# Expert routing by comparison of all pairs, with GpSimd listing tokens and tiles 1 and 2 transposed beside tile 0's products

**Trace summary.** The page is one execution under the profiler, slowest core; times in us unless marked ns, Lnnn a source line. Parts: engine busy times, 40 slices in busy tenths (PEclk is TensorE's granted clock), DMA queues, the critical chain, the costliest instruction groups (busy, mean ns, idle before and its releaser), DMA issues.

```text
span 984.5 us, 13630 instructions
## 1 busy us (share of the span) xinstructions
PE 914.6 (93%) x4762; PEld 741.7 (75%) x4762; DVE 455.8 (46%) x582; ACT 355.4 (36%) x521; POOL 235.5 (24%) x245
## 2 busy tenths in 40 slices
PE   6998999999999999989899999994699989999995
PEld 5787888888888867646688888873587877788874
DVE  5665221122212113432323332346968797877884
ACT  6854121112111112312322221345236575565652
POOL 0011000000000100000000110120335576877784
PEclk8999999999999999999999999996799999999998
DMA  9983001100110696662000003494368879786722
GB/s 379 379 299 118 22 33 43 43 22 23 43 43 7 238 404 283 271 242 104 4 1 0 1 14 149 163 346 155 92 201 332 332 263 348 247 305 226 268 65 89
DMA packets 42315, 162.34 MB, mean 165 GB/s; under 512 B 11945, under 2 KB 16425, under 8 KB 31736
## 3 DMA queue, kind: packets, MB, share of 16 engines
q1 hardware_dynamic: 25728, 129.32, 35.2%
q0 software_dynamic: 15216, 27.33, 8.0%
q10 hardware_dynamic: 1296, 4.72, 1.2%
HBM read 144.51 MB, written 44.71 MB: 192 GB/s over the span
## 4 chain that ended last, share of the span: by engine, by line
PE 71%; DVE 8%; DMA 8%; issue 5%; ACT 4%; POOL 2%; DVEq 1%; ACTq 1%; SPq 0%; POOLq 0%
PE ps L1637 12%; PE ps L1639 12%; PE ps L1638 12%; PE ps L565 5%; PE ps L567 5%; PE ps L566 5%; DMA acc_rows<-x,idxr 3%; PE ps L1052 3%; DMA t_ring<-in_vc 2%; ACT Wh L1805 2%; DMA x<-acc_rows,idx 2%; DVE Wl L1862 2%; PE ps L548 2%; PE ps L549 2%; PE ps L550 2%
## 5 line engine op out<-in xcount | busy, mean ns | idle before, releaser
L1862 DVE TENSOR_TENSOR Wl<-raw,Wh x45 | 102.8, 2295 | 40.4 <-ACT Wh L1805 40.4
L1805 ACT CAST Wh<-raw x45 | 85.4, 1910 | 14.1 <-issue 11.8
L1637 PE MATMUL ps<-Wh,e_xTh 128*128 (+1 forms) x216 | 87.7, 406 | 1.2 <-DVE e_xTl L1867 1.2
L565 PE MATMUL ps<-f_win_h,f_hTh 128*128 128x512 f32 x216 | 85.9, 398 | 0.6 <-DVE f_hTl L457 0.6
L1638 PE MATMUL ps<-Wl,e_xTh 128*128 (+1 forms) x216 | 85.1, 394 | 0.0
L1639 PE MATMUL ps<-Wh,e_xTl 128*128 (+1 forms) x216 | 84.9, 393 | 0.0
L567 PE MATMUL ps<-f_win_l,f_hTh 128*128 128x512 f32 x216 | 84.3, 390 | 0.0
L566 PE MATMUL ps<-f_win_h,f_hTl 128*128 128x512 f32 x216 | 84.1, 389 | 0.0
L274 POOL TENSOR_SCALAR f_st<-f_st 128x1 f32<-128x1 f32 x20 | 4.3, 217 | 269.9 <-ACT f_junk L354 223.2
L1723 POOL DMA_INDIRECT xg<-h_rows,idx x28 | 45.3, 1620 | 50.6 <-DVE idx L1582 29.2
L1637 PE MATMUL ps<-f_rg_h,f_cTh 128*128 128x512 f32 x144 | 56.7, 394 | 0.0
(11 more groups left out here) (318 smaller groups left out, 2012.4 us busy)
## 6 DMA issues: line engine op xcount, KB each, us to landing
raw<-in_w_e SPq DMA_DIRECT2D x48, 1024.0 KB, 6.9
t_ring<-in_kc SPq DMA_DIRECT2D x8, 1024.0 KB, 12.7
t_ring<-in_vc SPq DMA_DIRECT2D x8, 1024.0 KB, 8.5
f_win_raw<-in_w_in SPq DMA_DIRECT2D x3, 2048.0 KB, 22.7
f_xin<-in_x SPq DMA_DIRECT2D x9, 512.0 KB, 3.6
x_rows<-f_xin SPq DMA_DIRECT2D x9, 512.0 KB, 2.6
acc_rows<-x SPq DMA_DIRECT2D x9, 512.0 KB, 6.0
f_rg_raw<-in_w_out SPq DMA_DIRECT2D x2, 2048.0 KB, 10.1
```

The costliest lines, as they stand in the source:

```text
L565: pe.matmul(ps[:, bank, :], hTh[:, c, :], win_h[i][:, c, :], start=(c == 0), stop=False)
L1637: pe.matmul(out, xh, wh, start=(n == 0), stop=False)
L1805: act.copy(Wh[q][:, ds(off, PIECE)], raw[q][:, ds(off, PIECE)]).then_inc(hi_ok[q], 1)
L1862: dve.tensor_tensor(Wl[q][:, ds(off, PIECE)], raw[q][:, ds(off, PIECE)], Wh[q][:, ds(off, PIECE)].bitcast(F32), ALU.subtract).then_inc(lo_ ...
```

**Old kernel.**

| | us |
|---|---|
| time, median of 3 runs (lowest to highest) | 989.36 (987.19 to 993.08) |
| span of the profiled execution (no other time of it is given) | 984.5 |
| TensorE busy | 914.6 (93%) |
| VectorE busy | 455.8 (46%) |
| ScalarE busy | 355.4 (36%) |
| GpSimd busy | 235.5 (24%) |
| TensorE busy in 672 to 698 us (routing; granted clock 0.54) | 7.01 of 26 |
| TensorE busy in 698 to 711 us (tile 0; granted clock 0.84) | 9.52 of 13 |

**Task.**

```python
def hierarchical_moe(h, ...):
    g_logits = (t @ w_group) + b_group                      # 4 groups
    g_prob = softmax(g_logits); g_idx = argmax(g_logits); g_p = max(g_prob)
    e_logits = ((t @ w_router) + b_router).reshape(-1, 4, 4)
    e_sel = e_logits of the chosen group                    # 4 experts
    top_v, top_i = lax.top_k(e_sel, 2)
    top_w = softmax(top_v) * g_p
    # SwiGLU experts, 16 of 1024 -> 256 -> 1024, weighted by top_w
    a = silu(t @ w_gate[e]) * (t @ w_up[e]) * gate
    y = sum over the two experts of a @ w_down[e]
```

**Patch.** The first expert is chosen as before inside the group; then the two top experts are found by comparing all 16 pairs of the four selected logits and counting, for each, how many lie above it. `An`'s first half (tokens) and the first expert's rests of `Wl` are done by GpSimd. Which of a token's two rows comes second is carried through a fourth set of gate columns instead of through the indices. Tile 1 is transposed ahead of tile 0's products, tile 2 behind them.

```diff
 GpSimd, routing
+        def rest_of_first(q, h):
+            cols = slice(h * FC * D // 2, (h + 1) * FC * D // 2)
+            pool.wait_ge(keep["hi_ok"][q], 1)
+            return pool.tensor_tensor(keep["Wl"][q][:, cols], keep["raw"][q][:, cols], keep["Wh"][q][:, cols].bitcast(F32),
+                                      ALU.subtract)
+        rest_of_first(0, 0)
+        rest_of_first(0, 1).then_inc(keep["lo_ok"][0], 1)
+        rest_of_first(1, 0)
+        pool.wait_ge(A_ok, 1)
+        pool.tensor_tensor(An[:, 0, :, :], A[:, :, :], bcast(nrow, NTILE), ALU.mult).then_inc(nA_ok, 1)
+        rest_of_first(1, 1).then_inc(keep["lo_ok"][1], 1)
 VectorE, routing
-        then(r(m["m1"][:, :], sel[:, :, :], AX_X, ALU.max))
-        first_of(H[:, 0, :, :], sel[:, :, :], m["m1"][:, :], m["k1"][:, :])
-        then(dve.scalar_tensor_tensor(out=sel[:, :, :], in0=H[:, 0, :, :], scalar=-3.0e38, in1=sel[:, :, :], ...
-        then(r(m["m2"][:, :], sel[:, :, :], AX_X, ALU.max))
-        first_of(H[:, 1, :, :], sel[:, :, :], m["m2"][:, :], m["k2"][:, :])
-        then(v(HS[:, :, :], H[:, 0, :, :], H[:, 1, :, :], ALU.add))
-        v(Ms[:, 0:NT, :].rearrange("p t (e g) -> p t e g", g=EG), bcast4(HS[:, :, :], EG), own, ALU.mult).then_inc(M_ok, 1)
+        then(v(prod[:, :, :, :], by_col, by_row, ALU.subtract))
+        then(v(prod[:, :, :, :], prod[:, :, :, :], ties..., ALU.is_gt))
+        then(r(above[:, :, :], prod[:, :, :, :], AX_X, ALU.add))
+        v(by_place(Ms[:, 0:NT, :]), bcast4(above[:, :, :], EG), bound(both), ALU.is_lt).then_inc(M_ok, 1)
+        then(v(one[:, :, :], G1[:, :, :], bcast(halves[:, 1, :], 4), ALU.mult))
+        then(v(by_place(M[:, 0, :, :]), bcast4(above[:, :, :], EG), bound(one), ALU.is_lt))
+        v(M[:, 1, :, :], Ms[:, 0:NT, :], M[:, 0, :, :], ALU.subtract)
...
-        then(dve.tensor_scalar(ta[:, :], pos[:, :], 0.5 - P / 2, 1.0 / P, ALU.add, ALU.mult))
-        then(dve.tensor_scalar(tb[:, :], ta[:, :], WHOLE, None, ALU.add))
+        then(dve.tensor_scalar(tb[:, :], pos[:, :], 1.0 / P, WHOLE, ALU.mult, ALU.add))
...
-        v(An[:, 0, :, :], A[:, :, :], bcast(nrow_b[:, :], NTILE), ALU.mult).then_inc(nA_ok, 1)
...
-        then(dve.tensor_copy(IDXR[:, :], none[:, :]))
-        then(dve.scalar_tensor_tensor(out=none[:, :], in0=sec[:, :], scalar=-LATER * P, in1=none[:, :], ...
-        dve.tensor_copy(IDX[:, :], none[:, :]).then_inc(idx_ok, 1)
+        v(IDX[:, :], val[:, :], none[:, :], ALU.add).then_inc(idx_ok, 1)
...
-        for q in range(3):
-            last = v(G[:, q, :, :], A[:, :, :], bcast(W3[:, q, :], NTILE), ALU.mult)
+        for q in range(4):
+            last = v(G[:, q, :, :], A[:, :, :], bcast(W4[:, q, :], NTILE), ALU.mult)
 GpSimd, experts
         for j in range(XG):
             fetch(j)
+        pool.wait_ge(hi_ok[2], 1)
+        pool.tensor_tensor(Wl[2][:, 0:PIECE], raw[2][:, 0:PIECE], Wh[2][:, 0:PIECE].bitcast(F32), ALU.subtract).then_inc(
+            lo_ok[2], 1)
 ScalarE, experts
         round_xT(0, 0)
+        round_xT(1, 1)
 VectorE, experts
-        rest_of_first(0)
-        rest_of_first(1)
         rest_of_xT(0, 0)
         tables(dve)
-        rest_of_first(2)
+        rest_of_xT(1, 1)
 TensorE, experts
-            if 1 <= s < NTILE - 1:
+            if s != 1 and s < NTILE - 1:
                 turn(s + 1, like + 1)
             gate_up(s, like, *owners[s])
             if s == 0:
                 pe.wait_ge(routed, 1)
...
             if s == 0:
-                turn(1, 1)
+                turn(2, 2)
```

More of the change, by code:

```diff
@@ L51 @@
 NTAB = NTILE + 2
-NCST = 4 + NT + NTAB + NE + P + 2 * NT
+NCST = 4 + NT + NTAB + NE + P + 2 * NT + EE * EE
+CENTRE = P / 2 - 0.5
 WHOLE = 1.5 * 2 ** 23
@@ L1258, in routing_stage @@
     d4, t4a, t4b, G1, sel = (sb("c", n, [P, NT, 4]) for n in ("d4", "t4a", "t4b", "G1", "sel"))
-    H = sb("c", "H", [P, 2, NT, EE])
-    HS = sb("c", "HS", [P, NT, EE])
+    above, both, one = (sb("c", n, [P, NT, 4]) for n in ("above", "both", "one"))
+    halves = sb("c", "halves", [P, 2, NT])
     m = {n: sb("c", n, [P, NT]) for n in ("gmax", "gsum", "gp", "kg", "k1", "k2", "m1", "m2", "dm", "ex", "den", "rden")}
@@ L1268, in routing_stage @@
     scan = [sb("c", f"scan{i}", [P, 2 * NE]) for i in range(2)]
-    pos, ta, tb, tile, rr = (sb("c", n, [P, K2]) for n in ("pos", "ta", "tb", "tile", "rr"))
+    pos, tb, tile, rr = (sb("c", n, [P, K2]) for n in ("pos", "tb", "tile", "rr"))
     A = sb("b", "A", [P, K2, NTILE], BF16)
     An = sb("c", "An", [P, 2, K2, NTILE], BF16)
-    G = sb("b", "G", [P, 3, K2, NTILE], BF16)
-    W3, W_ = sb("c", "W3", [P, 3, K2], BF16), sb("c", "W_", [P, K2])
+    G = sb("b", "G", [P, 4, K2, NTILE], BF16)
+    W4, W_ = sb("c", "W4", [P, 4, K2], BF16), sb("c", "W_", [P, K2])
     warm = sb("c", "warm", [P, 1])
@@ L1283, in routing_stage @@
     irow_b = sb("a", "irow_b", [P, P], BF16)
-    nrow_b, second = sb("a", "nrow_b", [P, K2], BF16), sb("a", "second", [P, K2])
-    sec = sb("c", "sec", [P, NTILE])
     ones_ok, h_st = sem("ones_ok"), keep["h_st"]
@@ L1299, in routing_stage @@
     moves, irow, nrow, p1 = cst[:, c:c + NE], cst[:, c + NE:c + NE + P], cst[:, c + NE + P:c + NE + P + K2], pad[:, 1:2]
+    ties = cst[:, NCST - EE * EE:NCST]
     BT = lambda n: slice(4, 6) if n % 2 else slice(0, 2)
@@ L1468, in pe_gates @@
         for i in range(K2):
-            last = pe.matmul(ps[:, 4, 0:3 * NTILE].rearrange("p (a n) -> p a n", a=3), big_b[:, i, :], G[:, :, i, :],
+            last = pe.matmul(ps[:, 4, 0:4 * NTILE].rearrange("p (a n) -> p a n", a=4), big_b[:, i, :], G[:, :, i, :],
                              start=(i == 0), stop=(i == K2 - 1))
@@ L1504, in dve_program @@
         for k in range(2):
-            then(dve.tensor_scalar(MR[:, k, :, NE], tok[:, :], -1.0, 1000.0, ALU.add, ALU.mult))
+            then(dve.tensor_scalar(MR[:, k, :, NE], tok[:, :], 1000.0, -1000.0 - CENTRE, ALU.mult, ALU.add))
+        for k in range(2):
+            then(dve.tensor_scalar(halves[:, k, :], tok[:, :], 1.5 - k, None, ALU.mult))
         dve.wait_ge(lgt_ps, NT)
@@ L1521, in dve_program @@
         then(v(prod[:, :, :, :], EL, g1e, ALU.mult))
-        v(G1[:, :, :], G1[:, :, :], bcast(tok[:, :], 4), ALU.mult)
+        v(both[:, :, :], G1[:, :, :], bcast(halves[:, 0, :], 4), ALU.mult)
         then(r(sel[:, :, :], prod[:, :, :, :].rearrange("p t g e -> p t e g"), AX_X, ALU.add))
-        then(r(m["m1"][:, :], sel[:, :, :], AX_X, ALU.max))
-        first_of(H[:, 0, :, :], sel[:, :, :], m["m1"][:, :], m["k1"][:, :])
-        then(dve.scalar_tensor_tensor(out=sel[:, :, :], in0=H[:, 0, :, :], scalar=-3.0e38, in1=sel[:, :, :],
-                                      op0=ALU.mult, op1=ALU.add))
@@ L1528, in dve_program @@
-        then(r(m["m2"][:, :], sel[:, :, :], AX_X, ALU.max))
-        first_of(H[:, 1, :, :], sel[:, :, :], m["m2"][:, :], m["k2"][:, :])
-        then(v(HS[:, :, :], H[:, 0, :, :], H[:, 1, :, :], ALU.add))
-        own = G1[:, :, :].rearrange("p t (o g) -> p t o g", o=1).to_broadcast([P, NT, EE, EG])
-        v(Ms[:, 0:NT, :].rearrange("p t (e g) -> p t e g", g=EG), bcast4(HS[:, :, :], EG), own, ALU.mult).then_inc(M_ok, 1)
-        for k in range(2):
-            then(v(M[:, k, :, :].rearrange("p t (e g) -> p t e g", g=EG), bcast4(H[:, k, :, :], EG), own, ALU.mult))
+        by_row = sel[:, :, :].rearrange("p t (i o) -> p t i o", o=1).to_broadcast([P, NT, EE, EE])
@@ new lines, in dve_program @@
+        by_col = sel[:, :, :].rearrange("p t (o j) -> p t o j", o=1).to_broadcast([P, NT, EE, EE])
+        then(v(prod[:, :, :, :], by_col, by_row, ALU.subtract))
+        then(v(prod[:, :, :, :], prod[:, :, :, :], ties.rearrange("p (o i j) -> p o i j", o=1, i=EE).to_broadcast(
+            [P, NT, EE, EE]), ALU.is_gt))
+        then(r(above[:, :, :], prod[:, :, :, :], AX_X, ALU.add))
+        by_place = lambda t: t.rearrange("p t (e g) -> p t e g", g=EG)
+        bound = lambda t: t[:, :, :].rearrange("p t (o g) -> p t o g", o=1).to_broadcast([P, NT, EE, EG])
@@ new lines, in dve_program @@
+        v(by_place(Ms[:, 0:NT, :]), bcast4(above[:, :, :], EG), bound(both), ALU.is_lt).then_inc(M_ok, 1)
+        then(v(one[:, :, :], G1[:, :, :], bcast(halves[:, 1, :], 4), ALU.mult))
+        then(v(by_place(M[:, 0, :, :]), bcast4(above[:, :, :], EG), bound(one), ALU.is_lt))
+        dve.wait_ge(M_ok, 1)
+        v(M[:, 1, :, :], Ms[:, 0:NT, :], M[:, 0, :, :], ALU.subtract)
+        then(dve.scalar_tensor_tensor(out=t4a[:, :, :], in0=above[:, :, :], scalar=1.0, in1=sel[:, :, :],
+                                      op0=ALU.is_equal, op1=ALU.mult))
@@ L1536, in dve_program @@
+        r(m["m1"][:, :], sel[:, :, :], AX_X, ALU.max)
+        then(r(m["m2"][:, :], t4a[:, :, :], AX_X, ALU.add))
         v(m["dm"][:, :], m["m2"][:, :], m["m1"][:, :], ALU.subtract).then_inc(d_ok, 1)
-        v(second[:, 0:NT], m["k1"][:, :], m["k2"][:, :], ALU.is_lt)
-        then(v(second[:, NT:K2], m["k2"][:, :], m["k1"][:, :], ALU.is_lt))
```

(48 more changed lines are left out.)

**Forecast.** Two stretches count: serial routing in small VectorE steps with TensorE mostly waiting, and the expert-tile entry. Gather gains about 2.5 us, entry some 4.4, perhaps 1.4 more, less transpose delay; together 6 to 7, taken as 6: 983.5 us (978.5 to 988.5).

**Outcome.** About level: a run takes 0.47% more time than it did.

The kernel with the change takes 994.94 us (median of 6 runs, 992.15 to 995.96), the kernel before 989.0 us (6 runs, 987.19 to 993.08): a ratio on record of 1.0047 with a 95% interval of 1.0026 to 1.0068 (the quotient of the two medians, 1.0060, lies inside it). It is slower by about half a per cent. The profiled execution took 995.96 us, its span is 994.2 us.

A forecast was written before the change was run, and what follows sets the result against it.

The forecast's parts named there:

- within half a per cent: Whole kernel: the changed kernel's time lies within half a per cent of the kernel before; chance 0.34.
- The step that failed: Routing: GpSimd takes three 1024-column subtractions, ending near 682.3, and the 0.76 us token product, ending near 683.7, beside VectorE.
- GpSimd's own time: Routing: each 1024-column GpSimd subtraction takes about 2.6 us, from 1.28 us for 512 columns.
- The other side: Routing: GpSimd's subtractions run at half speed beside busy VectorE, token product and gather some 7 us later; about 994 us.
- Shorter selection: Routing, logits to expert list: four larger steps, about 1.3 us, replace 3.1 us; later work gives some 0.5 back.
- Entry: Entry into expert tiles: less TensorE waiting between tile 0's and tile 1's products saves some 4.4 us, perhaps 1.4 more.
- the clock: Expert tile 1: perhaps 1.4 us more saved, because seven of its products ran at half the clock after idle time.
- transposes placed ahead: Entry: tile 1's transposes, 1.06 us, ahead of tile 0's products delay those by 1 to 1.5 us.
- Moving the weight subtraction off VectorE: Ahead of tile 0: the 4.49 us subtraction leaves VectorE but adds little, having ended just as tile 0's input was ready.

**Why the prediction was wrong.**

Forecast were 983.5 us (978.5 to 988.5) and, with a chance of 0.57, a faster kernel; measured were 994.94 us against 989.0, 0.47% slower by the ratio, just inside "within half a per cent", which had 0.34. The main cause: GpSimd's subtractions make VectorE's routing steps stand still until the running GpSimd instruction ends. With the same arithmetic put back on VectorE, and all else of the change kept, the kernel takes 988.48 us, where the kernel before took 991.22 in the same rounds: 0.29% faster (0.09 to 0.49). With GpSimd's subtractions added alone to the kernel before it takes 1002.0 us, 1.1% slower (0.75 to 1.47).

- **The step that failed** was to let GpSimd work beside VectorE at no cost to VectorE. GpSimd's own time was forecast well: 2.6 us for 1024 columns, worked out from twice a 1.28 us row, and 2.36 us measured. But, in the kernel as changed, three VectorE steps of 0.2 to 0.3 us took 2.00, 2.33 and 2.37 us beside them, 5.9 us more; the 18 0/1 matrices that place the tokens took 6.07 us for 3.01, 3.1 us more; the four products that make the gate columns 7.46 us for 2.76, 4.7 us more. The first two sums lie on the way to the indices by which GpSimd gathers the first expert tile's rows: less the 0.7 us token product that GpSimd took over, they are 8.3 us, and that is the distance between the indices with GpSimd's arithmetic (22.15 us after the first routing step) and without it (13.86 us).
- **Why the steps stand.** The Trainium skill, page "SBUF — State Buffer", section "Who interferes with whom", says that GpSimd has no port of its own but VectorE's second pair, that a VectorE instruction with two SBUF inputs contends with a GpSimd instruction that reads SBUF, and that the loser waits for the whole instruction. The traces agree: 2.00 to 2.37 us beside subtractions of 2.36 us, 0.71 us when these are cut to 0.71 us, and no delay for a reduction (0.19 us) or for a step with one input in PSUM (1.23 us). The page also has a `tensor_scalar` in a two-port mode among those that contend; a bf16 `tensor_scalar` took 2.39 us here for its usual 0.24.
- **The other side was named, with the wrong mechanism.** The prediction's strongest way to a slower kernel, told as the less likely case, was GpSimd at half speed beside a busy VectorE, about 994 us. That the time came out there is luck: GpSimd kept its speed and VectorE lost its own. The trace before held the sign, far ahead of the routing, at the very 1.28 us row from which the prediction took GpSimd's price. Two of VectorE's four equal subtractions there, and GpSimd's instructions beside the first of the two:

```profile
68.31 4.00 DVE L438 TENSOR_TENSOR f_rg_l<-f_rg_raw,f_rg_h 128x1024 fp32r<-128x1024 f32 x1
72.23 1.21 DVE L438 TENSOR_TENSOR f_rg_l<-f_rg_raw,f_rg_h 128x1024 fp32r<-128x1024 f32 x1
```

```profile
67.39 1.53 POOL L292 TENSOR_SCALAR_AFFINE_SELECT f_wsTs<-f_wsTs 64x512 f32<-64x512 f32 x1 [34.16 <-DMA f_wsT<-in_wsT]
68.90 1.28 POOL L294 TENSOR_TENSOR f_w_pool<-f_w_pool,f_mixed 128x512 f32<-128x512 f32 x1
70.15 1.08 POOL L296 TENSOR_SCALAR_AFFINE_SELECT f_wsT<-f_wsT 128x1024 f32<-128x1024 f32 x1
```

  The subtraction beside GpSimd took 4.00 us instead of 1.21 and ended 1.1 us, about its own length, behind the last of the three. GpSimd's price was read there, and what it cost VectorE was not. Later in the same trace GpSimd is the one that stands: one of its 128x1 steps took 1.99 us, where the median is 0.19, and ended 0.05 us behind a VectorE subtraction.
- **Shorter selection: right.** The comparison of all pairs starts writing the list 3.16 us after the first routing step instead of 4.90. Without GpSimd's arithmetic, and so with the token product still on VectorE, the indices come 2.5 us earlier than before; about 2.3 had been forecast.
- **Entry: right in kind, too large in size.** Forecast were 4.4 us, and perhaps 1.4 more from the clock, less 1 to 1.5 us for transposes placed ahead. Of the expert tiles, tile 1's transposes ahead of tile 0's products and tile 2's behind them cut the gap between the two tiles' products from 6.4 to 1.2 us, 5.2 us saved. But without GpSimd's arithmetic tile 0's first product comes 13.5 us behind the indices, against 9.8 before: 1.6 us for the transposes placed ahead, and 2.1 us because the steps that bring the flag of a token's second row into the gate columns stand ahead of tile 0's rest (6.25 us for 4.17 from indices to last gate column). And tile 0's products there took 6.6 us for 5.7, as the first four ran at 0.58 to 0.78 us for 0.39 to 0.50 before: the granted clock was 0.50, the lower of its two levels, from 703.9 to 705.7 us, after TensorE had been idle for 2.9 us ahead of the transposes. The last two terms, 2.1 and 0.9 us, were missing from the sum; the three together leave 0.6 us of the 5.2. So even without GpSimd's cost the change gains 3.1 us, measured from the first routing step to tile 1's first product (2.5 and 0.6), not 6 to 7. The 1.4 us of the clock lie behind that event: in the kernel as changed tile 1's products ran at 0.39 to 0.40 us from the second on, where seven took 0.63 us or more at half the clock before, but from tile 1's first product to the end of the span it is 273.9 us against 274.2, and 271.7 to 275.6 us in the traces of the four experiments, so that whether they reached the end is not shown. With the old order of transposes put back, the kernel as changed took 1000.42 us.
- **Moving the weight subtraction off VectorE gave nothing back.** The 4.48 us on VectorE ahead of tile 0 cost less than the 8 us of standing still that GpSimd's version causes ahead of the indices; and from the indices to tile 0's first product it is 13.5 us with the subtraction on VectorE and 14.1 us without it, because the gate-column products then stand still.

**What to carry to other kernels.**

Before arithmetic goes to GpSimd, look at what VectorE does meanwhile: if it runs a chain of short steps with two inputs in SBUF, each may cost as long as the GpSimd instruction that happens to run, here 2.3 us for 0.2. A long GpSimd operation belongs beside reductions, steps with one input in PSUM, or an idle VectorE. When a price is read from a row, look at what its neighbours took too. And when a change bundles parts, price each from the same starting event in the trace: here tile 0's first product came 10.1 us later and tile 1's only 4.9, because a gap 5 us shorter hid the rest.

**What was not expected of the hardware.**

Cutting GpSimd's work into smaller instructions shortened each wait (0.71 us for 2.33) but hardly the sum, because VectorE's steps then wait one by one. And turns are not always taken: routing steps got through after one GpSimd piece, while one 576-column product, issued with no wait ahead of it, stood for 6.41 us across eight pieces in a row; and in every trace of this case a VectorE subtraction far ahead of the routing stood until the last of three GpSimd instructions was done (4.0 us for 1.21). The missing wait alone does not decide it: in the same run four of the 0/1 matrices, also issued with none, each got through after one piece (0.76 to 0.77 us). Nor does the recorded start: in the kernel as changed the product that stood had begun at 704.11 us, 0.30 us ahead of GpSimd's subtraction, though starts on GpSimd are rough. What decides was not tried.
